# T2 on VectorE, a product on GpSimd, copies ahead of splits, and another order of T4 and T1, in a two-layer trunk of seven-product feed-forwards

### Which function is being tuned?

```python
def swiglu(x, w_gate, w_up, w_down):
    return (jax.nn.silu(x @ w_gate) * (x @ w_up)) @ w_down

def reference(x, ...):
    for layer in range(DEPTH):                      # DEPTH = 2
        x = x + FFN_RES * swiglu(rmsnorm(x, ffn1_norm[layer]), ffn1_w_gate[layer], ffn1_w_up[layer], ffn1_w_down[layer])
        h = rmsnorm(x, mix_norm[layer])
        x = x + (even_mixer(h, ...) if layer % 2 == 0 else odd_mixer(h, ...))
        x = x + FFN_RES * swiglu(rmsnorm(x, ffn2_norm[layer]), ffn2_w_gate[layer], ffn2_w_up[layer], ffn2_w_down[layer])
    return x
```

### What does the change do?

T2 is added by VectorE, each half right behind the split of the P7 piece that it must follow, and no longer by GpSimd. GpSimd makes the product of the second gate-by-up half (`hidden2`) where a block follows another block; `q7` gets a second buffer. T4 and T1 are issued by halves: T4 half 0, T1 half 0, T4 half 1, T1 half 1. ScalarE does the copies of P7 and of C21 and Q3 out of PSUM for both banks ahead of the splits of their step, not each behind a split. P1's copies come for both banks together, behind the first split of their step. VectorE's block sums, `hidden1` and the C11 addition move to other places between its splits. In a tail the split of the fourth piece is moved ahead of the sums of x (on ScalarE ahead of the squares), and the next one ahead of the root of the norm.

```diff
--- before.py
+++ after.py
@@ -177,7 +177,7 @@
     h_hi, h_lo = (at(name, [P, H_PLACES, S], f32r, ARENA + kb * KB) for name, kb in (("h_hi", 56), ("h_lo", 84)))
 
     turns = [at(f"turn{n}", [P, 2, N], f32, ARENA + (112 + 4 * n) * KB) for n in range(3)]
-    q7 = at("q7", [P, 2, N], f32, ARENA + 148 * KB)
+    q7s = [at(f"q7_{n}", [P, 2, N], f32, ARENA + (148 + 4 * n) * KB) for n in range(2)]
     h_tail = at("h_tail", [P, TB, TAIL], f32, ARENA + 112 * KB)
     xg_left, xg_right = (at(name, [P, QUART, S], f32, ARENA + kb * KB) for name, kb in (("xg_left", 116), ("xg_right", 148)))
     raw = at("raw", [P, 6, 2 * N], f32, ARENA + 124 * KB)
@@ -350,6 +350,10 @@
     def c21_place(i):
 
         return turns[i % 3]
+
+    def q7_place(i):
+
+        return q7s[i % 2]
 
     def stage(n):
 
@@ -637,6 +641,14 @@
                                        fill=-sign, base=-off, pattern=[[-1, HEADS], [0, SPAN]],
                                        channel_multiplier=1).then_inc(rsel_ready if n == 3 else radd_step, 1)
 
+            def hidden2(f, i, b):
+
+                n = 2 * block_no(f, i) + b + 1
+                pool.wait_ge(c22_added, n)
+                pool.wait_ge(g2_acted, n)
+                place = q7_place(i)[:, b, :]
+                pool.tensor_tensor(place, place, c21_place(i)[:, b, :], ALU.mult).then_inc(h2_made, 1)
+
             def block_sums(f, q, i):
 
                 u = block_no(f, i)
@@ -655,13 +667,12 @@
                 for kp in range(2):
                     split("P3", kp)
                     from_b12(pair_b, kp).then_inc(t3_landed[kp], 16)
-                for kp in range(2):
-                    split("P7", kp)
-                    pool.tensor_tensor(place(pair_b, kp), place(pair_b, kp), place(pair_a, kp), ALU.add).then_inc(t2_ready, 1)
+                if q and UNITS[q - 1][0] == "U":
+                    for b in range(2):
+                        hidden2(f, i - 1, b)
                 for kp in range(2):
                     pool.wait_ge(t2_ready, 2 * u + kp + 1)
                     pool.dma_start(place(pair_c, kp), place(pair_b, kp), accum_op=ALU.add).then_inc(t4_landed[kp], 16)
-                for kp in range(2):
                     from_b12(pair_a, kp).then_inc(t1_landed[kp], 16)
 
             def feed_forward(f):
@@ -844,6 +855,7 @@
                     turned(n, (4, 5))
                     turned(n, (6, 7))
                     split_hi(p + 2)
+                    split_hi(p + 3)
                     for j in range(2):
                         for b in range(TB):
                             act.wait_ge(x_arrived[2 * j], 16)
@@ -853,15 +865,15 @@
                     split_hi(p + 2)
                     turned(n, (4, 5))
                     turned(n, (6, 7))
+                    split_hi(p + 3)
                     if n == 3:
                         chunk_squares(f - 1, 1)
                     else:
                         for b in range(TB):
                             act.wait_ge(xo_added, 8 * (n == 5) + TB + b + 1)
                             square(b, 1)
-                split_hi(p + 3)
+                split_hi(p + 4)
                 column_root(n)
-                split_hi(p + 4)
                 sum_hi(f, "X3")
                 sum_hi(f, "X7")
                 split_hi(p + 5)
@@ -899,43 +911,48 @@
                 was = UNITS[q - 1] if q else None
                 z, a = role(f, q, "Z"), role(f, q, "A")
                 for s in range(7):
-                    for b in range(2):
-                        if q == 0 and (s, b) == (0, 0):
-                            for tb in range(TB):
-                                tail_out(f, tb)
-                        split_hi(at_ + 2 * s + b + 2)
-                        if s == 1:
-                            act.wait_ge(unit_done, at_ + 2)
-                            if i:
-                                act.wait_ge(h1_made, u)
-                            else:
-                                act.wait_ge(slo_ready, 4 * f + 3)
-                            act.activation(p1_place(i)[:, b, :], bank[z[b]][:, :], ACT.Copy).then_inc(p1_copied, 1)
-                        if s == 2:
+
+                    if s == 2:
+                        for b in range(2):
                             act.wait_ge(unit_done, at_ + 4)
                             act.wait_ge(rcol_ready, FFNS[f][2] + 1)
                             if i:
                                 act.wait_ge(h2_made, u)
                             act.activation(q3_place(i)[:, b, :], bank[a[b]][:, :], ACT.Copy, scale=rneg[:, b:b + 1])\
                                 .then_inc(q3_copied, 1)
-                        if s == 3 and q == 0:
-                            hidden(f, None, b)
-                        if s == 3 and was and was[0] == "U":
-                            hidden(f, was[1], b)
-                        if s == 4:
+                    if s == 4:
+                        for b in range(2):
                             act.wait_ge(unit_done, at_ + 8)
-                            if i:
-                                act.wait_ge(h_turned, tile_no(f, i - 1, 3) + 1)
+                            if i < 2:
+                                act.wait_ge(slo_ready, 4 * f + 4)
                             else:
-                                act.wait_ge(slo_ready, 4 * f + 4)
-                            act.activation(q7[:, b, :], bank[a[b]][:, :], ACT.Copy, scale=rneg[:, 2 + b:3 + b]).then_inc(q7_copied, 1)
-                            if was and was[0] == "U":
-                                hidden(f, was[1], 2 + b)
-                        if s == 5:
+                                act.wait_ge(h_turned, tile_no(f, i - 2, 3) + 1)
+                            act.activation(q7_place(i)[:, b, :], bank[a[b]][:, :], ACT.Copy, scale=rneg[:, 2 + b:3 + b])\
+                                .then_inc(q7_copied, 1)
+                    if s == 5:
+                        for b in range(2):
                             act.wait_ge(unit_done, at_ + 10)
                             if not i:
                                 act.wait_ge(h_turned, tile_no(f, None, 1) + 1)
                             act.activation(c21_place(i)[:, b, :], bank[z[b]][:, :], ACT.Copy).then_inc(c21_copied, 1)
+                    for b in range(2):
+                        split_hi(at_ + 2 * s + b + 2)
+                        if q == 0 and (s, b) == (0, 0):
+                            for tb in range(TB):
+                                tail_out(f, tb)
+                        if (s, b) == (1, 0):
+                            for c in range(2):
+                                act.wait_ge(unit_done, at_ + 2)
+                                if i:
+                                    act.wait_ge(h1_made, u)
+                                else:
+                                    act.wait_ge(slo_ready, 4 * f + 3)
+                                act.activation(p1_place(i)[:, c, :], bank[z[c]][:, :], ACT.Copy).then_inc(p1_copied, 1)
+                        if s == 3 and q == 0:
+                            hidden(f, None, b)
+                        if s in (3, 4) and was and was[0] == "U":
+                            hidden(f, was[1], 2 * (s - 3) + b)
+                        if s == 5:
                             act.wait_ge(c11_added, u + b + 1)
                             act.activation(p1_place(i)[:, b, :], p1_place(i)[:, b, :], ACT.Silu, scale=rcol[:, b:b + 1])\
                                 .then_inc(g1_acted, 1)
@@ -1268,16 +1285,15 @@
                     turned_lo(n, k)
                 if n == 0:
                     split_lo(p + 2)
+                split_lo(p + 3)
                 x_sums(f)
-                split_lo(p + 3)
                 column_mean(n)
+                split_lo(p + 4)
+                column_invert(n)
                 sum_lo(f, 0)
-                column_invert(n)
-                split_lo(p + 4)
-                sum_lo(f, 1)
-                sum_lo(f, 2)
                 split_lo(p + 5)
-                sum_lo(f, 3)
+                for s in range(1, 4):
+                    sum_lo(f, s)
 
             def tail_out(f, tb):
 
@@ -1332,20 +1349,11 @@
                 at_ = UNIT_AT[f][q]
                 was = UNITS[q - 1] if q else None
                 a, second = role(f, q, "A"), role(f, q, "B")
+                pair_a, pair_b = raw_pair(f, q)[:2]
                 for s in range(7):
+                    if s == 1 and was and was[0] == "U":
+                        block_before(f, was[1], 2)
                     for b in range(2):
-                        if q == 0 and (s, b) == (0, 0):
-                            for tb in range(TB):
-                                tail_out(f, tb)
-                        if was and was[0] == "U" and s < 2:
-                            block_before(f, was[1], 2 * s + b)
-                        if was and was[0] == "D" and (s, b) == (0, 0):
-                            column_adds(f, was[1], 1)
```

(27 more changed lines are left out.)

### What does the profiler show before the change?

The page is one execution under the profiler, slowest core; times in us unless marked ns, Lnnn a source line. Parts: engine busy times, 40 slices in busy tenths (PEclk is TensorE's granted clock), DMA queues, the critical chain, the costliest instruction groups (busy, mean ns, idle before and its releaser), DMA issues. The chain is left out here.

```text
span 1897.3 us, 21442 instructions
## 1 busy us (share of the span) xinstructions
PE 1814.0 (96%) x8265; PEld 1474.0 (78%) x8265; DVE 1077.3 (57%) x1220; ACT 856.9 (45%) x1225; POOL 386.4 (20%) x304
## 2 busy tenths in 40 slices
PE   8999999999999899999999999999999989999999
PEld 6777877888668677877877778778888877778777
DVE  4666356368864766446446673573556366653652
ACT  6554244247764655235246552453312265542541
POOL 0431021028860222022002220220013002310310
PEclk9999999999999999999999999999999999999999
DMA  5666266223113366346325662562233316563561
GB/s 158 142 142 161 69 144 163 67 78 89 56 35 111 71 164 170 107 91 175 112 67 123 155 158 86 133 157 77 84 96 99 113 47 151 134 171 73 134 178 45
DMA packets 144593, 217.54 MB, mean 115 GB/s; under 512 B 8096, under 2 KB 59500, under 8 KB 144492
## 3 DMA queue, kind: packets, MB, share of 16 engines
q1 hardware_dynamic: 116940, 153.24, 24.8%
q0 software_dynamic: 27520, 62.92, 19.7%
q10 hardware_dynamic: 32, 0.01, 0.0%
HBM read 193.08 MB, written 2.10 MB: 103 GB/s over the span
## 5 line engine op out<-in xcount | busy, mean ns | idle before, releaser
L1186 DVE TENSOR_TENSOR w_lo<-raw,w_hi 128x1024 fp32r<-128x1024 f32 x444 | 605.5, 1365 | 609.5 <-ACT w_hi L781 608.1
L781 ACT ACTIVATE w_hi<-raw 128x1024 fp32r<-128x1024 f32 x444 | 469.9, 1059 | 869.4 <-PE bank L1689 697.5
L1687 PE MATMUL bank<-w_hi,xg_hi 128*128 128x512 f32 x800 | 322.8, 404 | 34.7 <-ACT q L931 16.3
L1689 PE MATMUL bank<-w_hi,xg_lo 128*128 128x512 f32 x800 | 316.1, 395 | 0.0
L1688 PE MATMUL bank<-w_lo,xg_hi 128*128 128x512 f32 x800 | 316.0, 395 | 0.0
L652 POOL DMA_DIRECT2D raw<-in_ffn_w_up x80 | 110.1, 1668 | 952.7 <-DVE w_lo L1186 952.7
L1687 PE MATMUL bank<-w_hi,h_hi 128*128 128x512 f32 x704 | 275.6, 392 | 0.0
L1689 PE MATMUL bank<-w_hi,h_lo 128*128 128x512 f32 x704 | 274.1, 389 | 0.0
L1688 PE MATMUL bank<-w_lo,h_hi 128*128 128x512 f32 x704 | 273.9, 389 | 0.0
L1687 PE MATMUL bank<-w_hi,s_hi 128*128 128x512 f32 x480 | 192.8, 402 | 29.6 <-ACT turn L938 28.4
L1687 PEld LDWEIGHTS bank<-w_hi,xg_hi 128*128 128x128 f32 x800 | 152.9, 191 | 77.8 <-ACT q L931 23.9
(11 more groups left out here) (225 smaller groups left out, 2141.0 us busy)
## 6 DMA issues: line engine op xcount, KB each, us to landing
raw<-in_ffn_w_down SPq DMA_DIRECT2D x88, 512.0 KB, 4.5
raw<-in_ffn_w_gate SPq DMA_DIRECT2D x80, 512.0 KB, 4.4
raw<-in_ffn_w_up POOLq DMA_DIRECT2D x80, 512.0 KB, 9.3
raw<-in_ffn_w_up SPq DMA_DIRECT2D x40, 512.0 KB, 8.4
raw<-raw POOLq DMA_DIRECT2D x40, 512.0 KB, 6.5
raw<-in_od_w_in SPq DMA_DIRECT2D x24, 512.0 KB, 3.7
raw<-in_ev_w_in SPq DMA_DIRECT2D x20, 512.0 KB, 3.7
raw<-in_ffn_w_gate SPq DMA_DIRECT2D x16, 256.0 KB, 2.9
```

Of the source, the lines that this page charges most:

```text
L781: act.activation(w_hi[:, stage(n), :], raw[:, one.slot, :], ACT.Copy).then_inc(whi_ready, 1)
L1186: dve.tensor_tensor(w_lo[:, stage(n), :], raw[:, pieces[n].slot, :], raws(w_hi[:, stage(n), :]), ALU.subtract)\
L1687: pe.matmul(dst, a[0], b[0], start=start, stop=False, skip_group_check=more)
L1689: return pe.matmul(dst, a[1], b[0], start=False, stop=stop, skip_group_check=more)
```

### How fast was the old version?

| what | value |
|---|---|
| median of 3 runs | 1895.66 us (1893.91 to 1897.34) |
| the profiled execution's own time | 1899.1 us |
| its span | 1897.3 us |
| TensorE matmuls busy | 1814.0 us (96%) |
| VectorE busy | 1077.3 us (57%) |
| ScalarE busy | 856.9 us (45%) |
| GpSimd busy | 386.4 us (20%) |
| granted TensorE clock, mean | 0.989 |
| DMA queue of GpSimd (software) | 62.92 MB, 19.7% of 16 engines |

### What was expected?

The prediction took TensorE, busy for 96% of the span, as the bound, with only its waits to win. Copies (38 to 44 us) and tails (8 to 12) sum to about 52: 1895.7 less 52 is 1844 us, between 1833 and 1861.

### Did it help?

The edit saved 3.2% of the run time.

| what | before | after |
|---|---|---|
| median | 1896.5 us (1893.91 to 1898.82, 4 runs) | 1835.61 us (1833.17 to 1839.22, 4 runs) |
| profiled execution, its span | 1899.1 us, 1897.3 us | 1839.22 us, 1837.4 us |
| TensorE matmuls busy | 1814.0 us | 1797.4 us |
| VectorE, ScalarE, GpSimd busy | 1077.3, 856.9, 386.4 us | 1088.3, 857.1, 322.5 us |
| granted clock, mean | 0.989 | 0.995 |

The ratio is 0.9681 with a 95% interval of 0.966 to 0.9702, so the change takes 60.9 us off, near the low end of the forecast range.

A forecast was written before the change was run, and what follows sets the result against it.

The forecast's parts named there:

- the waits of TensorE for the two copies out of PSUM: TensorE's waits for the partial-product copies at L938 (28.4 us) and L931 (16.3 us): 38 to 44 of 44.7 us back.
- the copies no longer stand behind a split that waits: On ScalarE, the short copies (0.59 us) come late behind a split whose tile is still being summed; the change frees them.
- the earlier transfers: GpSimd's queued accumulating transfers: first estimated over 4 us earlier, T1 some 4 us earlier; the last landed 13.56 us after issue.
- T4's first transfer goes over 4 us earlier: In the transfer queue, T2 on VectorE and T4's first half not waiting for T2's second: first transfer over 4 us earlier.
- its second half comes no later: In the transfer queue, T4's second half, now behind a T1 half, was estimated to come no later than before.
- the strongest way to the other side: A 3.4 us transfer ahead of T4's second half in 20 blocks: 68 us added, about 1919 us; chance of slower 0.04.
- VectorE has room for T2 at about 1.2 us a half: VectorE, 57% busy, has room for 40 T2 additions, each half estimated at 1.2 us from a subtraction of equal width.
- moving the fourth piece's split ahead of the sums of x: In four tails, the split TensorE needs goes ahead of four VectorE sums: about 3 us each, 8 to 12 of 16.3.
- a risk to the transfers only: GpSimd's new products, or a busier VectorE, might lose the transfers' earlier start: 68 us added against 45 won.
- its two terms: Copy waits in the blocks, 38 to 44 us back, and the tails, 8 to 12 us; sum about 52 us.

### Why was the prediction right, and what it left out?

The forecast was 1844 us (1833 to 1861); the time is 1835.6 us, against 1896.5 us before.

**The main cause of the gain is T2's move from GpSimd to VectorE.** T2 is a sum of weight tiles that must be made before the transfers for two further sums, T4 and T1, can go out. In the changed kernel with T2 back on GpSimd and the old order of issue, the time was 1895.7 us, ratio 0.9984 to the kernel before; with the order of issue alone put back it was 1835.7 us, as in the changed kernel. The other way round, with ScalarE's copies back in their old places and T2 on VectorE, it was 1846.7 us: some 50 of the 61 us stood without the copies' new places. So T2's move carries nearly all of the gain in the presence of the rest. Two things in the traces go with it: T4's first transfer is issued 1.5 us after the start of T2's addition and not 5.9 us, with ScalarE's waits for these transfers down from 164.2 to 52.8 us, and VectorE's subtractions no longer run beside a GpSimd addition (1365 ns in the mean before, 1251 ns after). How the gain divides between the two was not tried. The kernel with T2 put back is also not the kernel before in this respect: its splits of T2 waited 96.8 us for GpSimd's additions, and those of the kernel before only 7.6 us, so a part of its loss is one that the kernel before did not have. The new places of VectorE's block sums, first products and C11 addition were not put back by themselves; with T2 on GpSimd they and all else won 1.9 us together (1895.7 against 1897.6 us of the kernel before beside it).

**Step: the waits of TensorE for the two copies out of PSUM, 28.4 + 16.3 = 44.7 us, will be won but for a few.** Right: all of them are gone, and the forecast was 38 to 44 us. One wait of 1.2 us for a low half (what VectorE makes of a weight tile) stands where the longest wait for a copy was.

**Step: these waits are won because the copies no longer stand behind a split that waits.** This was the weaker of the two reasons that the prediction gave; the other was the earlier transfers. With the copies back behind their splits, and T2 still on VectorE, only 2.3 us of waits for a copy returned, and the time was 1846.7 us. With the copies first and T2 on GpSimd the waits for copies were gone too, but waits for low halves of weights (43.8 us, against 15.5 in the changed kernel) and of hidden tiles (13.8 us, against none) stood in their place. That kernel also bore the product on GpSimd, with about 9.4 us of those waits, so the copies and the other moves may have won some 10 us there that the product took back; no run tried them without it. The copy was the last link of a chain whose cause was the late transfer: a wait list names the last releaser, and taking that one away shows the next.

**Step: T4's first transfer goes over 4 us earlier, and its second half comes no later, though a T1 half now stands ahead of it in the queue.** Right: 4.4 us earlier, and the strongest way to the other side, a transfer of 3.4 us added in each block, did not come. With T4 and T1 issued in the old order TensorE waited 14.8 us for low halves in 17 gaps, against 15.5 us in 17. Issuing by halves neither won nor lost.

**Step: VectorE has room for T2 at about 1.2 us a half.** Right: 1219 ns in the mean. Its busy time rose by 11.0 us only.

**Step: in the tails, which begin each feed-forward, moving the fourth piece's split ahead of the sums of x gives 8 to 12 us.** Over-sized. The prediction looked at the gap ahead of the fourth split and not at what comes next in VectorE's order. The gap of 3.49 us became 0.28 us, and 2.31 us came at the tail's output; the first tail kept its gap of 4.0 us. Of waits the tails gave 4.5 us (16.3 before, 11.8 after). With the old order of the tail put back they had 14.4 us, so 2.6 us belong to that order, and the time was 1839.2 us, 3.6 us more, not clear of the runs' spread.

**Left out: the product on GpSimd costs time.** GpSimd makes the second half of the gate-by-up product in the 12 blocks that follow another block. While it does, VectorE's own two products take 3.98 us and not 1.28 us, and in each of the 12 TensorE then waits about 0.8 us for the next low half. With that product back on VectorE the kernel took 1824.5 us, 11 us less than the changed one, and these 12 waits were gone. The prediction named GpSimd's new product as a risk to the transfers only. The Trainium skill, page SBUF — State Buffer, section "SBUF: two separate sides", says that VectorE and GpSimd share one pair of ports that is held for a whole instruction, and that a VectorE operation with two SBUF inputs contends for it with a GpSimd operation that reads SBUF. The runs agree in kind: a product took 683 ns alone and about 2.0 us (3.98 for two) beside GpSimd's.

**Left out: a gap can cost more than its length.** Idle time gives this balance: 44.7 (copies) + 4.7 (hidden tiles) + 4.5 (tails: 16.3 before; after, 4.9 for low halves and 6.9 for the tail's hidden columns) - 9.4 (the 12 new waits behind the products) - 1.2 (the one low half where a copy was waited for) = 43.3 us, which is what TensorE's idle time fell by. The span fell by 59.9 us. The other 16.6 us are busy time of the same matmuls. That gaps do this is shown by the run in which a gap was added to each block of the changed kernel: 74.1 us of waits brought 43.6 us of longer matmuls with them, and the clock went from 0.995 to 0.970.

Between before and after, the lost clock (what the mean lacks of 1, times the span) is 0.011 x 1897.3 = 20.9 us against 0.005 x 1837.4 = 9.2 us, so by an estimate at most about 12 of the 16.6 us: in the run with the added gaps the same sum gives 0.030 x 1954.2 = 58.6 us, 49 us more, where the matmuls took only 43.6 us longer. The rest goes with the number of gaps rather than with the clock, as the run with T2 back on GpSimd suggests: 0.993 of clock, 13.3 us lost, only 4 us more than in the changed kernel, but 1812.7 us of matmuls, 15.3 us more, with 63 of the waits of this balance and not 20. Such differences are good to some 3 us, since with only the order of issue put back, at the same clock and number of waits, the matmuls were busy for 1794.3 us and not 1797.4.

A gap in the kernel before that was followed by a lower clock, in TensorE's timeline, and then three stretches around it (stretch; us; busy us and instructions of PE, PEld, DVE, ACT and POOL; granted clock; DMA share; GB/s):

```profile
899.39 0.50 PE L1687 MATMUL bank<-w_hi,s_hi 128*128 128x512 f32 x1 [2.07 <-ACT turn L938]
```

```profile
890.00:900.00 10.00, 7.93 (x35) 5.99 (x34) 4.17 (x4) 6.38 (x10) 0.00 (x0) 1.00 1.08 306
900.00:905.00 5.00, 5.00 (x17) 3.93 (x16) 2.44 (x4) 2.54 (x4) 0.00 (x0) 0.66 0.81 262
905.00:910.00 5.00, 5.00 (x24) 4.14 (x23) 4.47 (x6) 1.70 (x3) 0.00 (x0) 1.00 0.47 147
```

After 2.07 us of idleness the granted clock is 0.66 in the mean of the next 5 us, part of it at the lower level of 1.2 GHz, and 17 matmuls are done where 24 follow at 2.4 GHz. The Trainium skill, page TensorE: Matmul & The Clock Gate, section "What's actually happening", says that the clock has these two levels and is lowered when the engine has not been busy enough; the trace agrees. Not every gap did this: behind one of 3.46 us at 625.76, in the second tail of the kernel before, the granted clock stayed at 1.00.

So the time fell within the range in part by luck. The forecast's sum of about 52 us (the middles of its two terms make 51) came near 60.9 us because errors on one side (the tails over-sized, the cost of the product, 9.4 us of waits, put at nothing) and on the other (16.6 us of shorter matmuls and 4.7 us of waits for hidden tiles put at nothing) partly cancelled.

### What carries over to other kernels?

When an in-order engine is waited for, ask what held it, and whether the next consumer of the same late data would wait as well: here moving the copies without the earlier source, though with the product's cost in the same kernel, won 1.9 us, and making the shared source earlier won nearly everything. Before work is given to GpSimd to relieve VectorE, look at what VectorE does at that moment with two SBUF operands; measured here, sharing four short products was slower for VectorE than doing all four. Count a gap of TensorE of two to four microseconds with the slower matmuls that may follow it (2.2 us a gap where 20 gaps of 3.7 us were added), not by its length alone.

### What was not expected of the hardware?

- Two VectorE products of 128x512 took 3.98 us beside two GpSimd products of the same size (3.01 us), against 1.28 us alone: the pair cost VectorE more than GpSimd's whole work on it would have (1.28 us).
- Gaps of about 3.7 us (74.1 / 20) cost another 2.2 us each in slower matmuls, and one of 2.07 us was followed by 5 us at a mean clock of 0.66, while one of 3.46 us was not followed by a lower clock.
- T2 on GpSimd took 2399 ns a half in the kernel before and 2898 ns (115.4 us for 40) in the changed kernel with T2 put back, where in one block VectorE's two splits ahead came as one run of 2.42 us that reached into the first addition. That the overlap is the reason was not tried by itself.
